# A fused attention and expert layer: the spread of the inverse sums on ScalarE, low halves on GpSimd, and an expert item's small products moved

### What is the reference?

```python
hn = rms_norm(x, attn_norm_g);  q, k, v = split(hn @ w_in)
out_a = softmax over a band of +-128 keys, with a sink       # 8 heads
out_b = three dilated windows, merged by their denominators  # 8 heads
x = x + concat([out_a, out_b]) @ w_out
hf = rms_norm(x, ffn_norm_g)
top 4 of 32 experts by hf @ w_router + b_router, gates by softmax
a = xg @ w1[e] + b1[e];  glu, lin = a[:, :1024], a[:, 1024:]
act = min(glu, 7) * sigmoid(1.702 * min(glu, 7)) * (clip(lin, -7, 7) + 1)
y = act @ w2[e] + b2[e];  x = x + gate * y, summed by token
```

### What does the change do?

In attention `spread` moves from VectorE to ScalarE and `att_low` from VectorE to GpSimd, placed between its tables and the low halves of `w_out`. The high halves of `w_out` are made in units 24 to 55 and no longer 32 to 63. The steps of a group are shifted: ScalarE spreads at unit 2, copies at 5 and splits at 7, and TensorE's turn comes one pair later; the last turn comes ahead of the last product by the values. In the expert stage the lists of all items lie in bank 5; `turn_act` follows the bias directly, ahead of chunk 0, and `turn_x` follows `list_slots` after chunk 4.

```diff
         def list_at(j):
-            return bank(5)[0:CAP, 400:404] if isinstance(j, int) and j < 2 else bank(6)[0:CAP, 0:4]
+            return bank(5)[0:CAP, 400:404]
...
# GpSimd
-            for it in (2, 3):
-                for s in range(2):
-                    bias_tables("b", it, s)
-            for c in range(4):
+            def att_low(g):
+                pool.wait_ge(att_hi_done, g + 1)
+                pool.tensor_tensor(att_lo[g][:, :], att[g % 4][:, :], xt_hi[:, g, :].bitcast(F32), ALU.subtract
+                                   ).then_inc(att_lo_done, 1)
+
+            def wout_low(c):
...
+            bias_tables("b", 2, 0)
+            bias_tables("b", 2, 1)
+            att_low(0)
+            att_low(1)
+            att_low(2)
+            bias_tables("b", 3, 0)
+            att_low(3)
+            bias_tables("b", 3, 1)
+            att_low(4)
+            wout_low(0)
+            wout_low(1)
+            att_low(5)
+            wout_low(2)
+            att_low(6)
+            wout_low(3)
+            att_low(7)
...
# ScalarE
+            def spread(g):
+                act.wait_ge(recip_ready, g + 1)
+                if g >= 4:
+                    act.wait_ge(att_lo_done, g - 3)
+                act.activation(att[g % 4][:, :].rearrange("p (u d) -> p u d", d=HD),
+                               recip[:, 8 * (g % 2):8 * (g % 2) + 8].unsqueeze(2).to_broadcast([P, 8, HD]), ACT.Copy
+                               ).then_inc(recip_spread, 1)
...
-                if n >= UN and u % UN == 3:
+                if n >= UN and u % UN == 2:
+                    spread(n // UN - 1)
+                if n >= UN and u % UN == 5:
                     copy_recip(n // UN - 1)
-                if n >= UN and u % UN == 6:
+                if n >= UN and u % UN == 7:
                     att_high(n // UN - 1)
-                if kind == "b" and u % 2 == 1:
+                if 24 <= n < 56 and n % 2 == 1:
...
+            spread(NP - 1)
             copy_recip(NP - 1)
...
# VectorE
-                    elif u % UN == 2:
-                        spread(g)
-                    elif u % UN == 4:
+                    elif u % UN == 6:
                         normalise(g)
-                    elif u % UN == 7:
-                        att_low(g)
-            invert("b", 3, 1)
-            spread(NP - 1)
+                if n == 4 * 16 - 2:
+                    invert("b", 3, 1)
             normalise(NP - 1)
-            att_low(NP - 1)
...
# TensorE
-                if n >= 5 and n % 4 == 1:
+                if n >= 6 and n % 4 == 2:
                     turn_recip(n // 4 - 1, n + 2)
                 if n >= 1:
                     values(*pair(n - 1))
+            turn_recip(NP - 1, 4 * NP + 1)
             values("b", 3, 7)
-            turn_recip(NP - 1, 4 * NP + 1)
...
                     add_bias(i)
+                    if isinstance(i, int) and i == 1:
+                        pe.wait_ge(b2_added, 2)
+                    turn_act(i - 1)
                 for k in range(W1C):
...
                 pe.wait_ge(act_lo_done, i)
+                pe.wait_ge(list_read, i + 3)
                 for k in range(CH - W1C):
...
                 def between(k):
-                    if k == 0:
-                        if isinstance(i, int) and i == 1:
-                            pe.wait_ge(b2_added, 2)
-                        turn_act(i - 1)
...
                     if k == 4:
+                        if isinstance(i, int) and i == 1:
+                            pe.wait_ge(b2_added, NT)
+                        elif not isinstance(i, int) or i >= 2:
+                            pe.wait_ge(y_ready, i - 1)
                         pe.wait_ge(act_lo_done, i)
                         list_slots(i + 2)
-                    elif k == 6:
-                        pe.wait_ge(list_read, i + 3)
                         turn_x(i + 1)
```

More of the change, by code:

```diff
@@ L317, in wout_hi, with wout_split @@
             return w_lo[:, c, :] if c < 2 else wout_hi_last[:, c - 2, :]
[L319 to L323, removed]
+        def wout_split(c):
+            it, j = c // 2, c % 2
+            return (wout_hi_last if j else w_lo)[:, it, :], raw[:, 2 + it + 2 * j, :]
         def paired(b, ap):
@@ L695, in _ @@
                     sink_exp(it, u // UN)
-                if n >= UN and u % UN == 3:
+                if n >= UN and u % UN == 2:
+                    spread(n // UN - 1)
+                if n >= UN and u % UN == 5:
                     copy_recip(n // UN - 1)
-                if n >= UN and u % UN == 6:
+                if n >= UN and u % UN == 7:
                     att_high(n // UN - 1)
-                if kind == "b" and u % 2 == 1:
-                    hi, loaded, _lo = wout_split(it, u // 8)
-                    piece = slice((u // 2) % 4 * 512, ((u // 2) % 4 + 1) * 512)
+                if 24 <= n < 56 and n % 2 == 1:
+                    c, m = (n - 24) // 8, (n - 24) // 2 % 4
+                    hi, loaded = wout_split(c)
+                    piece = slice(m * 512, (m + 1) * 512)
                     act.wait_ge(wout_in, 48)
                     act.activation(hi[:, piece], loaded[:, piece], ACT.Copy).then_inc(wout_hi_done, 1)
+            spread(NP - 1)
             copy_recip(NP - 1)
@@ L1011, in invert @@
                 dve.reciprocal(recip[:, u8], den[:, u8]).then_inc(recip_ready, 1)
[L1013 to L1018, removed]
             def normalise(g):
@@ L1024, in normalise @@
                 dve.tensor_tensor(att[g % 4][:, :], bank(6 + g % 2), inverse[:, :], ALU.mult).then_inc(o_read, 1)
[L1026 to L1029, removed]
             def softmax_part(n):
@@ L1487, in turn @@
                 n = it * 8 + u // 2
-                if u % 2 == 1 and n % 4 == 2 and n >= 6:
-                    pe.wait_ge(recip_copied, (n - 2) // 4)
+                if u % 2 == 1 and n % 4 == 3 and n >= 7:
+                    pe.wait_ge(recip_copied, (n - 3) // 4)
                 for k in range(k1 - k0):
```

### What did one profiled run look like?

How to read it: one execution, slowest core, us unless ns; L and a number is a source line. 1 busy time by engine, 2 the same in 40 slices (tenths; PEclk the granted TensorE clock), 3 DMA queues, 4 the chain that set the end, 5 groups by cost and what they waited for, 6 DMA issues and landing times. The chain is left out here.

```text
span 1462.3 us, 20828 instructions
## 1 busy us (share of the span) xinstructions
PE 1421.0 (97%) x7108; PEld 1135.1 (78%) x7108; DVE 1247.7 (85%) x1248; ACT 1002.1 (69%) x863; POOL 244.6 (17%) x153
## 2 busy tenths in 40 slices
PE   8999989799999999999999999999999999999997
PEld 7886657676888888888878888888888888888885
DVE  6656774588999999999999999999999999999994
ACT  6436761345777777777777777777777777777773
POOL 2455351110110100101001111111001010010101
PEclk9999999889999999999999999999999999999999
DMA  7104005196999999999999999999999999999991
GB/s 278 58 0 116 1 2 201 56 370 246 393 392 387 374 370 383 372 383 375 378 382 377 378 369 379 382 376 381 369 374 376 378 375 382 377 378 379 374 360 34
DMA packets 121841, 450.34 MB, mean 308 GB/s; under 512 B 9056, under 2 KB 10096, under 8 KB 121808
## 3 DMA queue, kind: packets, MB, share of 16 engines
q1 hardware_dynamic: 113808, 421.84, 75.6%
q0 software_dynamic: 7392, 25.96, 8.1%
q10 hardware_dynamic: 608, 2.11, 0.4%
HBM read 433.09 MB, written 16.78 MB: 308 GB/s over the span
## 5 line engine op out<-in xcount | busy, mean ns | idle before, releaser
L1279 DVE TENSOR_TENSOR w_lo<-w,w_hi 128x2048 fp32r<-128x2048 f32 x384 | 858.8, 2282 | 20.2 <-ACT w_hi L753 20.1
L753 ACT ACTIVATE w_hi<-w 128x2048 fp32r<-128x2048 f32 x384 | 713.8, 1908 | 51.9 <-PE ps L1655 51.3
L1655 PE MATMUL ps<-w_hi,x_hi 128*128 128x512 f32 x1040 | 336.9, 405 | 2.6 <-DVE x_lo L1289 2.4
L1655 PE MATMUL ps<-w_lo,x_hi 128*128 128x512 f32 x1040 | 323.8, 393 | 0.0
L1655 PE MATMUL ps<-w_hi,x_lo 128*128 128x512 f32 x1040 | 322.5, 391 | 0.0
L1655 PEld LDWEIGHTS ps<-w_lo,x_hi 128*128 128x128 f32 x1040 | 196.7, 189 | 43.4
L1655 PEld LDWEIGHTS ps<-w_hi,x_lo 128*128 128x128 f32 x1040 | 196.3, 189 | 43.0
L1655 PEld LDWEIGHTS ps<-w_hi,x_hi 128*128 128x128 f32 x1040 | 186.8, 190 | 47.0 <-issue 13.3
L547 POOL DMA_INDIRECT out<-y_tok,s_idx x32 | 100.9, 3152 | 452.8 <-POOLq L546 452.8
L1655 PE MATMUL ps<-w_hi,act_hi 128*128 128x512 f32 x496 | 154.7, 393 | 1.4 <-issue 1.4
L1655 PE MATMUL ps<-w_hi,act_lo 128*128 128x512 f32 x496 | 154.4, 393 | 0.0
(11 more groups left out here) (260 smaller groups left out, 1425.6 us busy)
## 6 DMA issues: line engine op xcount, KB each, us to landing
w<-in_w SPq DMA_DIRECT2D x384, 1024.0 KB, 7.8
raw<-in_w_in SPq DMA_DIRECT2D x8, 1024.0 KB, 9.0
acc<-in_x SPq DMA_DIRECT2D x4, 512.0 KB, 5.3
raw<-in_w_out SPq DMA_DIRECT2D x2, 1024.0 KB, 10.5
raw<-in_w_out SPq DMA_DIRECT2D x1, 2048.0 KB, 17.4
hf_rows<-hf ACTq DMA_DIRECT2D x4, 512.0 KB, 2.6
out<-acc SPq DMA_DIRECT2D x4, 512.0 KB, 3.1
raw<-in_w_in SPq DMA_DIRECT2D x2, 512.0 KB, 8.6
```

The costliest lines, as they stand in the source:

```text
L753: act.activation(w_hi[slot(i, c) % HR][:, :], ring[slot(i, c)][:, :], ACT.Copy).then_inc(hi_done, 1)
L1279: dve.tensor_tensor(w_lo_at[slot(i, c)][:, :], at_c[:, :], w_hi[slot(i, c) % HR][:, :].bitcast(F32), ALU.subtract).then_inc(lo_done, 1)
L1655: last = pe.matmul(bank(b), lhs[:, k, :], rhs[:, cols], start=(begin and j == 0 and m == 0), stop=(end and j == len(pieces) - 1 and m == 2))
```

### How fast was the old version?

| what | value |
|---|---|
| time of 3 runs | 1460.66, 1462.42, 1464.42 us |
| profiled execution: its time, its span | 1464.21, 1462.3 us |
| PE, DVE, ACT, POOL busy over the span | 1421.0, 1247.7, 1002.1, 244.6 us |
| PE busy and granted clock, 174 to 184 us | 9.99 of 10 us, 1.00 |
| the same, 192 to 200 us | 5.64 of 8 us, 0.57 |
| the same, 216 to 224 us | 3.83 of 8 us, 0.77 |
| the same, 600 to 1000 us | 400 of 400 us, 1.00 |
| DMA, 600 to 1000 us; 350 to 400 us; 300 to 320 us | 378; 376; 396 GB/s |
| the eight copies of `spread` (DVE L1016), shortest, median, longest | 420, 479, 4504 ns |
| one `att_high` (ACT L680), one `att_low` (DVE L1028), medians | 618, 692 ns |

### Did it help?

The edit hardly moved the run time (-0.49%).

The changed kernel takes 1456.31 us (median of 16 runs, 1454.80 to 1461.31) against 1463.59 us for the kernel before (16 runs): a ratio of 0.9951, 95% interval 0.9945 to 0.9958, or about 7.2 us less. The profiled execution spans 1454.2 us; it was 1462.3.

A forecast was written before the change was run, and what follows sets the result against it. The prediction took TensorE to bound both attention and the expert stage. From 1462.4 us it took 6.5 for attention and 6 for the items, and added 1 for the `b2_added` wait: 1451 us, range 1444 to 1458.

The forecast's parts named there:

- the long stall: Late attention: the 4.17 us `spread` copy cost TensorE 3.13 us, then about 2.6 us more at clock 0.57.
- The copy held by GpSimd: Attention: `spread` copies, normally 420 ns, took 4.17, 2.58 and 4.50 us, each held by a 4.5 us GpSimd subtraction.
- "About 8 us go", less 1 us for ScalarE: Attention: `spread` on ScalarE, out of GpSimd's way, saves about 8 us; 1 us off because ScalarE gets tight.
- the early stall of 1.1 us: Early attention: a `spread` copy held beside a GpSimd subtraction cost TensorE 1.1 us.
- the one of 1.6 us: Late attention: the second of three long `spread` copies, 2.58 us, cost TensorE about 1.6 us.
- The gap at the end: Attention's end: the 4.17 us gap stays; the projection, waiting for four low halves, starts near 216.5 us, where it was 223.07.
- The items: Expert stage: two fewer TensorE restarts after small products save about 0.2 us an item, 6 us over 31 items.
- The wait for `b2_added`: Expert stage, ahead of chunk 0 of item 1: costs about 1 us once.
- The way to slower: ScalarE falls behind, GpSimd's chain delays `w_out`'s last low half 10 us, DMA-bound items give nothing: 1468 us; slower 0.04.

### Why the prediction came out as it did

The prediction was 1451 us from 1462.4, 11.4 us less, in a range of 1444 to 1458; measured were 1456.31 us and 7.2 us less. Direction and range held, and the sum was too large.

**The main cause.** About 3.9 us of the 7.2 come from attention and 3.2 from the items: with the attention part alone the ratio to the kernel before was 0.9973, with both 0.9951. Attention's gain needs two things together, the spread of the inverse sums on ScalarE and the shifted steps of a group, TensorE's turn one pair of units later among them. Each alone takes most of the long stall away and pays for it elsewhere. The traces show where; a period is the time from one group's reciprocal on VectorE to the next, and all are in us. The last four kernels have the changed items too.

| kernel | first five periods | sixth | first reciprocal to projection | to item 0's bias | ratio |
|---|---|---|---|---|---|
| before | 56.5 | 18.7 | 90.9 | 154.5 | 1 |
| before, spread on ScalarE | 61.5 | 13.8 | 89.2 | 153.9 | 0.9999 |
| shifted steps alone | 60.8 | 14.3 | 90.1 | 153.0 | 0.9979 |
| spread on ScalarE and shifted steps | 60.4 | 12.8 | 87.0 | 149.9 | 0.9947 |
| whole change, spread back on VectorE | 58.1 | 13.3 | 88.0 | 150.7 | 0.9966 |
| whole change | 58.1 | 13.3 | 86.1 | 149.9 | 0.9951 |

The items alone are worth 0.9978 (0.9951 by 0.9973), so the shifted steps alone gained nothing that the times show; their traced 1.5 us by item 0 lies within the interval. With both, and the low halves and the high halves of `w_out` back at their old places, the time was no different from the whole change: moving those halves shortened the first five periods by 2.2 us, and all of it was gone by item 0. It did soften the other case: with it, and the spread on VectorE, only one copy met a long subtraction, and about half of attention's gain stayed.

**The copy held by GpSimd: right.** The prediction read VectorE copies of 4.17, 2.58 and 4.50 us as held by GpSimd's 4.5 us subtractions, and put the stall and the half clock after it at 5.7 us. The period in which it fell shrank from 18.73 to 13.31 us, by 5.4. Each of these copies ended 0.27 to 0.28 us after the subtraction beside it: the one from 189.45 us at 193.62, the subtraction at 193.34. The Trainium skill's page "SBUF — State Buffer" ("SBUF: two separate sides") says that VectorE in a two-port mode, as for such a copy, and GpSimd share a pair of ports as an exclusive lock, held for a whole instruction; for these copies the trace agrees.

**"About 8 us go", less 1 us for ScalarE: the step that failed.** It counted the early stall of 1.1 us and the one of 1.6 us as gains too, took 1 us off for ScalarE, and put the shift of a group's steps at nothing. Instead the first five periods grew by 0.32, 0.23, 0.53, 0.42 and 0.10 us, 1.6 in sum, though the early stall in the first of them was gone; what follows the sixth gave 0.9. With the shifted steps alone, the spread on VectorE and both kinds of halves at their old places, the five grew by 4.3 us: the shift has a price, and the moved halves paid part of it back. In the changed kernel with the spread back on VectorE the five grew by the same 1.6 us, so this is not the spread's load on ScalarE. The waits of the weight loads that turn the probabilities point at the exponentials. From 124 to 225 us, before and changed (waited for: us in total, times, longest):

```profile
PEld ps L1491 <- ACT probs L659: 1.1, 3, 0.6
...
PEld ps L1505 <- ACT probs L677: 4.5, 9, 0.9
```

With the spread alone moved this wait was 0.7 us, with the shifted steps alone 6.6. Which of the shifted operations does it was not taken apart. That ScalarE has no room where TensorE waits for it at once was shown by the move alone: TensorE waited eight times for the spread, 7.3 us in all.

**The gap at the end: right in kind, late in time.** The prediction had the projection start near 216.5 us, behind the last subtraction on GpSimd, 6.5 us earlier than before. It waited 3.70 us for that subtraction and started at 218.45 us, 4.6 us earlier; attention ended later by what the five periods took. With the two operations of GpSimd swapped the projection started at 215.26 us and the kernel took 1453.79 us, so their order costs the change some 3 us by the ratios (0.9930 against 0.9951, with intervals that overlap slightly) and 2.5 by the start of item 2 in the traces.

**The items: right in kind, a little small.** Two restarts of TensorE fewer were put at 0.2 us an item, 6 us in all. An item fell from 35.45 to 35.28 us, by 0.17, and from item 2 to item 31 the lead grew by 5.1 us. Without the item part, items took 35.45 us again, which shows that it is the cause; that it is the shared restarts is read from the timeline, and was not tried one by one. Weight transfers kept up, at 379 GB/s. The wait for `b2_added` ahead of item 1's small products was put at 1 us; the step from item 1 to item 2 grew by 1.1.

**Left out of the sum:** after the loop over items TensorE sat 2.3 us ahead of the last w2 product where it had been 1.4. Of the 4.2 us that the sum was too large, attention is somewhat over half (6.5 us predicted, 3.9 measured) and the items are the rest (5 us net of the wait, 3.2 measured). The range held because it was wide enough for both misses, which went the same way.

The way to slower, with GpSimd's chain 10 us later and the items bound by transfers, took place in neither half: the projection started 4.6 us sooner, and the items got shorter.

### What carries over to other kernels?

When a stall is an operation held on one engine, moving the operation pays only if the consumer no longer stands right behind it. Look at what is queued ahead of it on the new engine, and move the consumer back by that much in the same step. Before an in-order engine gets more work near the end of a stage, put first what the next stage's first instruction waits for and whose inputs are ready. And price a saving per iteration together with what the first and last iterations lose: here 5.1 us of steady gain came to 3.2. Look for what a shift of steps costs in the periods that had no stall: here the repair of one period was paid for in five.

### What did the runs show of the hardware?

Among the copies and subtractions compared here, VectorE was held only beside GpSimd operations with two inputs. Beside the one-input scaling of a bias table (2.52 us, `TENSOR_SCALAR`), copies from SBUF to SBUF took 0.53 and 0.54 us (0.42 undisturbed) and two-input subtractions their usual 0.69; beside `TENSOR_TENSOR` on GpSimd copies took up to 4.50 us, and the same subtraction 1.32 to 2.35. The Trainium skill's page "SBUF — State Buffer", section "SBUF: two separate sides", states the lock for any GpSimd operation against a copy in a two-port mode; the copies of this case beside the one-input operation were not held to its end. The two operations differ in kind as well as in inputs, so the traces don't tell which of the two it hangs on. It goes both ways: a GpSimd subtraction that found VectorE ahead of it took 5.00 us where it takes 4.55.

GpSimd's indirect transfers, unchanged in size, last longer in the changed kernel: the median of the 34 gathers is 4397 ns, where it was 926 and stays 923 with the attention part alone. They are issued at another point of the item, where VectorE makes low halves of weights, and in the items TensorE waits for none of them. Each gather from 296 us on that started while VectorE made such a subtraction (all in the changed kernel, three in each of the other two) ended 0.79 to 0.82 us after one of these subtractions, and the others took 0.92 to 0.94 us. So such a gather lasts until a subtraction of VectorE ends; that the port is the reason is a reading, not a test.
